# Zero products in two softmax waits, and a later place for constants and convolution inputs in a two-layer decoder step

### What does this kernel compute?

```python
for i in range(DEPTH):                                  # 2 layers, D_MODEL 1024
    mp = adaln(c_prompt, w_ada[i], b_ada[i])            # silu(c) @ w + b, 6 chunks
    ms = adaln(c_sample, w_ada[i], b_ada[i])
    hp = modulate(rmsnorm(xp, g_mix[i]), mp[0], mp[1])
    hs = modulate(rmsnorm(xs, g_mix[i]), ms[0], ms[1])
    # layer 0: indexer-sparse attention with rotary; layer 1: forgetting attention
    op, ... = dsa_prompt(...) if i == 0 else fox_prompt(...)
    os_, ... = dsa_sample(...) if i == 0 else fox_sample(...)   # paged keys and values
    xp, xs = xp + mp[2] * op, xs + ms[2] * os_
    # gated MLP: up, causal convolution of width 3, silu, down
    fp, bp = conv_ffn(modulate(rmsnorm(xp, g_ffn[i]), mp[3], mp[4]), w_up[i], conv_w[i], conv_b[i], w_down[i], zeros)
    fs, bs = conv_ffn(modulate(rmsnorm(xs, g_ffn[i]), ms[3], ms[4]), w_up[i], conv_w[i], conv_b[i], w_down[i], state_conv[i])
    xp, xs = xp + mp[5] * fp, xs + ms[5] * fs
y = rmsnorm(xp, g_final), rmsnorm(xs, g_final)
```

### What does the change do?

Four things. TensorE issues 28 products of zeros into an unread bank ahead of the wait for the exponentials, and 5 ahead of the wait for the transposed probabilities. The constants that begin at `K_ROT` (rotary, masks) and the convolution inputs are issued behind the first `head0` panel, all by SyncE; the constants were behind the fourth `ada0a` panel, and the convolution inputs were issued by ScalarE. The waits for the constants stand now at their first uses. VectorE computes the first gain ahead of the first low half, and the second half of the first panel is split inside the chain of the norm.

```diff
@@ block.sync
             for x in range(8):
                 load_panel(sp, "ada0a", x // 4, x % 4, I["w_ada"][0], 0, KC, x * PC)
-                if x == 3:
-                    sp.dma_start(const[:, K_ROT:K_N], I["const"][:, K_ROT:K_N]).then_inc(S("in_const"), 16)
...
             for j, (c0, cols) in enumerate(((NH * HD, PC), (NH * HD + PC, PC), (IK0, 72), (IQ0, PC), (IQ0 + PC, PC))):
                 load_panel(sp, "head0", 0, j, wa, 0, KC, c0, cols)
+                if j == 0:
+                    for l in range(DEPTH):
+                        sp.dma_start(crow[20 * l:20 * l + 16, :], I["state_conv"][l].rearrange("b w f -> (b w) f")).then_inc(S("in_conv"), 16)
+                        sp.dma_start(crow[20 * l + 16:20 * l + 19, :], I["conv_w"][l]).then_inc(S("in_conv"), 16)
+                        sp.dma_start(crow[20 * l + 19:20 * l + 20, :], I["conv_b"][l:l + 1, :]).then_inc(S("in_conv"), 16)
+                    sp.dma_start(const[:, K_ROT:K_N], I["const"][:, K_ROT:K_N]).then_inc(S("in_const"), 16)
@@ pe_unread
-        def pe_unread(pe, n):
+        def pe_unread(pe, n, bank=2):
             for _ in range(n):
-                pe.matmul(ps[:, 2, 0:PC], zerosR[:, :], zerosR[:, 0:1].to_broadcast([P, PC]), start=True, stop=True)
+                pe.matmul(ps[:, bank, 0:PC], zerosR[:, :], zerosR[:, 0:1].to_broadcast([P, PC]), start=True, stop=True)
@@ act_mod
                     act.activation(hH[:, kc - 1, :], hT[:, kc - 1, :], ACT.Copy).then_inc(S("rms_hi"), 1)
+                if n == 0 and kc == 1:
+                    split_high(act, "head0", 0, 0, 1)
@@ dve_mod
                         .then_inc(S("rms_lo"), 1)
+                if n == 0 and kc == 2:
+                    split_low(dve, "head0", 0, 0, 1)
@@ pe_head
                 if 0 <= u < len(T) and rotates(l, u):
+                    if u == 0:
+                        pe.wait_ge(S("in_const"), 16)
@@ dve_head
+                if t == 0:
+                    dve.wait_ge(S("in_const"), 16)
@@ pe_samp
             ins.then_inc(S("sp_logits"), 1)
+            pe_unread(pe, 28, 3)
 
             pe.wait_ge(S("sp_e"), 2 + 2 * l)
...
             pe.transpose(ps[0:NS, 2, 0:P], pnx, ident).then_inc(S("sp_ptr"), 1)
+            pe_unread(pe, 5, 3)
             pe.wait_ge(S("sp_pts"), 3 + 3 * l)
@@ block.tensor
-            pe.wait_ge(S("in_const"), 16)
             for l in range(DEPTH):
@@ block.scalar
             act.activation(cT[:, :, 0:CC], ps[:, 4, 0:KC * CC].rearrange("p (k c) -> p k c", k=KC), ACT.Silu).then_inc(S("pr_silu"), 1)
-            for l in range(DEPTH):
-                act.dma_start(crow[20 * l:20 * l + 16, :], I["state_conv"][l].rearrange("b w f -> (b w) f")).then_inc(S("in_conv"), 16)
-                act.dma_start(crow[20 * l + 16:20 * l + 19, :], I["conv_w"][l]).then_inc(S("in_conv"), 16)
-                act.dma_start(crow[20 * l + 19:20 * l + 20, :], I["conv_b"][l:l + 1, :]).then_inc(S("in_conv"), 16)
...
                     ada_result(act, x - 1, 5)
-            split_high(act, "head0", 0, 0, 1)
@@ block.vector
-            dve.wait_ge(S("in_const"), 16)
             for l in range(DEPTH):
                 base = l * NADA
                 if l == 0:
-                    split_low(dve, "head0", 0, 0, 0)
                     dve.wait_ge(S("ad_out"), 8)
                 dve_gain(dve, 2 * l, ada[:, base + KC:base + 2 * KC, :], vT[:, 8 * l:8 * l + 8])
                 if l == 0:
-                    split_low(dve, "head0", 0, 0, 1)
+                    split_low(dve, "head0", 0, 0, 0)
                 dve_mod(dve, 2 * l)
```

### What does the profiler show before the change?

One profiled execution on the slowest core, in us unless ns is written; L12 is line 12 of the kernel. 1 busy time (PEld: TensorE's weight loads), 2 busy tenths in 40 slices (PEclk: granted clock), 3 DMA queues, 4 the chain that ended last, 5 costly groups with the idle time before them and its releaser, 6 DMA issues.

```text
span 1577.8 us, 29705 instructions
## 1 busy us (share of the span) xinstructions
PE 1490.2 (94%) x12024; PEld 1318.7 (84%) x12024; DVE 701.2 (44%) x1423; ACT 646.7 (41%) x1182; POOL 216.8 (14%) x320
## 2 busy tenths in 40 slices
PE   6898789998999999999999979998899999999998
PEld 4784477764899999999999877764799999999998
DVE  1536966553363333334353623333364344435444
ACT  4424336662144333334333545563144333325324
POOL 0230622231020000000000533212020000000012
PEclk9798889997999999999999999999999999999999
DMA  9427730036425454545132131035413232222221
GB/s 305 133 89 256 248 134 28 28 110 236 136 81 175 146 183 136 186 133 186 46 128 77 38 138 35 21 134 214 160 62 100 81 106 80 97 89 71 77 72 55
DMA packets 154470, 189.78 MB, mean 120 GB/s; under 512 B 6773, under 2 KB 148381, under 8 KB 150070
## 3 DMA queue, kind: packets, MB, share of 16 engines
q1 hardware_dynamic: 144930, 147.97, 29.1%
q0 software_dynamic: 5504, 36.18, 6.2%
q10 hardware_dynamic: 3936, 4.24, 0.9%
HBM read 183.73 MB, written 4.83 MB: 120 GB/s over the span
## 4 chain that ended last, share of the span: by engine, by line
PE 85%; DVE 6%; DMA 3%; ACT 3%; POOL 2%; issue 2%; ACTq 0%; SPq 0%; DVEq 0%; PEld 0%; POOLq 0%; PEldq 0%
PE ps L551 59%; PE ps L1310 4%; PE ps L1390 2%; PE ps L1378 2%; PE ps L1401 2%; PE ps L577 2%; PE ps L1332 2%; DMA ring<-in_w_ada 1%; PE ps L1691 1%; PE ps L1748 1%; PE ps L657 1%; PE ps L588 1%; DMA ring<-in_w_in_b 1%; DVE wL L535 1%; POOL wL L535 1%
## 5 line engine op out<-in xcount | busy, mean ns | idle before, releaser
L551 PE MATMUL ps<-hH,wH 128*128 128x260 f32 x2608 | 534.1, 286 | 17.9 <-DVEq L422 6.1
L551 PE MATMUL ps<-hH,wL 128*128 128x260 f32 x2608 | 528.6, 285 | 0.0
L551 PE MATMUL ps<-hL,wH 128*128 128x260 f32 x2608 | 527.7, 284 | 0.0
L535 DVE TENSOR_TENSOR wL<-ring,wH 128x1024 fp32r<-128x1024 f32 (+1 forms) x168 | 200.1, 1193 | 526.2 <-ACT wH L529 525.3
L551 PEld LDWEIGHTS ps<-hH,wH 128*128 128x128 f32 x2608 | 405.3, 190 | 27.5 <-issue 12.5
L529 ACT ACTIVATE wH<-ring 128x1024 fp32r<-128x1024 f32 (+1 forms) x182 | 188.0, 1033 | 549.6 <-PE ps L551 530.8
L551 PEld LDWEIGHTS ps<-hH,wL 128*128 128x128 f32 x2608 | 405.2, 190 | 0.0
L551 PEld LDWEIGHTS ps<-hL,wH 128*128 128x128 f32 x2608 | 404.7, 190 | 0.0
L1467 ACT ACTIVATE arena<-arena 128x128 f32<-128x128 f32 (+3 forms) x128 | 72.2, 565 | 86.7 <-DVE arena L1535 74.3
L2021 POOL COPY arena<-arena 128x10 f32 (+1 forms) x44 | 11.0, 249 | 516.5 <-ACT arena L1924 516.5
L1535 DVE CUSTOM_DVE_ANT_0 arena<-ps,const 128x128 f32<-128x128 f32 (+3 forms) x64 | 31.3, 490 | 83.8 <-issue 82.4
(11 more groups left out here) (317 smaller groups left out, 1711.2 us busy)
## 6 DMA issues: line engine op xcount, KB each, us to landing
ring<-in_w_ada SPq DMA_DIRECT2D x48, 1024.0 KB, 7.8
ring<-in_w_up SPq DMA_DIRECT2D x44, 1024.0 KB, 5.1
ring<-in_w_down SPq DMA_DIRECT2D x16, 1024.0 KB, 5.1
ring<-in_w_in_a SPq DMA_DIRECT2D x8, 1024.0 KB, 6.9
ring<-in_w_down SPq DMA_DIRECT2D x8, 768.0 KB, 4.3
ring<-in_w_in_b SPq DMA_DIRECT2D x6, 1024.0 KB, 5.3
ring<-in_w_o_a SPq DMA_DIRECT2D x4, 1024.0 KB, 8.8
ring<-in_w_o_b SPq DMA_DIRECT2D x4, 1024.0 KB, 10.3
```

What stands on the lines that cost most here:

```text
L535: eng.tensor_tensor(wL[:, h, 0:nk, 0:cols], panel_view(s)[:, HK * h:HK * h + nk, 0:cols], wH[:, h, 0:nk, 0:cols].bitcast(F32), ALU.subtrac ...
L551: ins = pe.matmul(ps[:, 2 * p + half, 0:HT], w[:, h, kc, t * P:t * P + P], mov[:, k0 + kc, half * HT:half * HT + HT], start=(first and kc ...
```

### How fast was the old version?

| what | before |
| --- | --- |
| time, median of three | 1579.72 us |
| profiled execution: its time, its span | 1579.58 us, 1577.8 us |
| busy share of TensorE (PE), VectorE (DVE), ScalarE (ACT), GpSimd (POOL) | 94%, 44%, 41%, 14% |
| chain that ended last: PE, DVE, DMA | 85%, 6%, 3% |
| DMA rate and TensorE's granted clock, 40 to 45 us | 348 GB/s, 0.61 |
| the same, 45 to 50 us | 326 GB/s, 0.50 |
| granted clock 376 to 380, 380 to 384, 384 to 388, 388 to 392 us | 0.87, 0.50, 0.50, 0.85 |
| granted clock 1095 to 1100, 1100 to 1105, 1105 to 1110 us | 0.92, 0.50, 0.90 |

### What was predicted before the run?

TensorE's products were taken to bound the kernel nearly everywhere, the change acting where TensorE waits. Start 4, layer 0 4 and layer 1 2.5 us sum to 10.5 us, so about 1569.5 us, range 1564.5 to 1575.5.

### Did it help?

Faster: a run takes 0.58% less time than it did.

The changed kernel takes 1570.12 us (median of five runs, 1566.2 to 1572.0) against 1579.11 us for the kernel before (five runs, 1578.09 to 1580.25). The ratio is 0.9942, with a 95% interval of 0.9932 to 0.9953: 9.0 us or 0.6% faster.

The account below looks back on a forecast made before the run.

Parts of the forecast that it names:

- 4 us at the start: Start of the kernel: modulation panels land earlier, limited then by TensorE's earlier work and freed slots; counted as 4 us.
- 4 us in layer 0: Samples' softmax, layer 0: kept clock gains 2.4 us in 64 products, 0.9 in transposes, 1 in four products; less overrun, 4.
- 2.5 us in layer 1: Samples' softmax, layer 1: with the clock kept by zero products, a gain of 2.5 us.
- The zero products, in place: TensorE's softmax wait of 3.19 us: 28 zero products fill about 3.3 us and keep full clock, gaining 4 and 2.5 us.
- what the held clock gives back: After the samples' softmax: gains of 4 and 2.5 us entered the sum whole; output panels' loads move with the products.
- The constants: Start, DMA queues: every panel queues behind their 1356 KB; with 440 KB of convolution inputs, 1.8 MB or 5.3 us leave.
- the convolution inputs: Start, DMA queues: their 440 KB leave the queue ahead of the panels; two of ScalarE's microseconds spent issuing also go.
- what ends the start: Start: TensorE's own work on earlier panels, and the slots it frees, then limit the panels, so 4 us is counted.
- the way in which the kernel turns slower: Inputs land some 8 us late; zero products at half clock overrun each wait by 2.7 us: about 1584 us, slower 0.04.
- The order around the gain and the splits: First norm: gain ahead of the low half (1.23 us) helps, the second half's split takes about as much back: 0.

### Why the prediction held, and which of its steps missed

The main cause is double, and each half was measured by itself. The zero products keep TensorE's clock at 2.4 GHz through the samples' softmax: alone they took the kernel from 1578.89 to 1575.47 us (ratio 0.9975, interval 0.9965 to 0.9986). The loads moved behind the panels let the first projection begin 5.4 us earlier: with them and without the zero products the kernel took 1574.09 us (0.9972, interval 0.9960 to 0.9985). The product of the two, 0.9947, agrees with the 0.9942 of the whole.

The forecast was 1569.5 us, a gain of 10.5; measured were 1570.12 us and 9.0. Its sum was 4 us at the start, 4 us in layer 0 and 2.5 us in layer 1. That the total came so close is in part luck: the start was put too low and the zero products too high.

- **The zero products, in place: right.** Forecast were gains of 4 and 2.5 us where the softmax waits. The stretch from the close of the logits to the first output product went from 23.2 to 19.1 us in layer 0 and from 21.8 to 19.0 us in layer 1: 4.2 and 2.8 us. The 28 products took 3.30 us, as forecast from the 0.12 us of the large ones, and the first 64 products on the values fell from 6.08 and 5.15 us to 3.66 us in both layers. TensorE's granted clock fell to 0.50 in this work before, behind a wait of 3.19 us, and was 1.00 after. The Trainium skill says the same of the mechanism, in "TensorE: Matmul & The Clock Gate", section "What's actually happening": a throttled clock is the default, and activity releases it. The trace agrees in this place: zero products, whose results nobody reads, kept the clock up.
- **Missed: what the held clock gives back.** The sum took those gains as net. The output projection behind them lost 0.6 us in layer 0 (47.86 to 48.49 us) and 1.3 us in layer 1 (47.73 to 49.02 us). It starts behind an idle TensorE of about 3.1 us, before and after the change, and at once or within a microsecond its products of 260 columns run at half clock, 0.64 us a pair instead of 0.40. That stretch lasted 3.4 us in layer 0 and 3.0 us in layer 1 before, and 4.5 and 5.9 us after the change. With the zero products alone the projections lasted 48.41 and 48.86 us, with everything but them 47.90 and 47.71 us, so the zero products bring it on; why the stretch gets longer is open. Net, they bring some 5 us by the profile (4.2 + 2.8 - 0.6 - 1.3), not 6.5; the timed runs with them alone gave 3.9 us (2.2 to 5.5).
- **The constants: right in kind, and the larger part of the start.** The forecast let every panel queue behind their 1356 KB; they were issued behind the fourth of eight modulation panels, so they could hold up only the panels behind that. The last modulation panel took 9.34 us to land before and 5.3 us after the change. With the constants alone put back among the modulation panels, the first rotary product came 3.1 us later (65.55 instead of 62.41 us).
- **Mis-sized: the convolution inputs.** They were priced by their bytes, 440 KB or 1.3 us at the rate of the panels, and the two microseconds that ScalarE spends issuing them were named and given no price. With these loads alone back at their old place, the first rotary product came 2.2 us later, and the way there was the issuing: the first sums of squares began 1.8 us later and ran at half clock (3.71 instead of 2.02 us), so TensorE was 3.4 us late before it had waited for any panel. The kernel before had the same half-clock stretch (3.66 us) and the kernel with the zero products alone did not (2.02 us), so some 1.7 us of this does not come in every execution. In the queues the loads cost more than their bytes, some 3.0 us of all engines. The page "DMA: Bandwidth & Descriptors" of the Trainium skill, section "Issuing engines are not separate DMA queues", says that loads issued by different engines run on the same 16 DMA engines and interleave. The traces agree: with these inputs on ScalarE's queue, SyncE's queue moved 4.26 MB from 8 to 24 us, and 5.32 MB in the changed kernel. It hardly reached TensorE, which waited 0.59 us for the last modulation panel and for none before it.
- **Missed in part: what ends the start.** The sum had the slots and TensorE's own work limit the panels, and left the late landing of the convolution inputs to the way in which the kernel turns slower, some 8 us behind the first norm result. TensorE's last modulation product came 7.4 us earlier: 3.4 us of that stood already at the first one (23.95 to 20.60 us), and 4.0 us came from the faster landing of the last panel. Of these 7.4 us, 2 were lost again in a wait of 5.78 us for the inputs. They landed at 45.31 us and their products ended at 47.92, while the first normalized chunk was complete at 47.30 us, so the wait alone is worth about half a microsecond. Start to first rotary product gained 5.5 us, against 4 forecast.
- **The order around the gain and the splits: 0 as forecast, but hardly tested.** The change computes the first gain before the first low half of the weights and splits the panel's second half inside the norm. With the old order the first rotary product came at 62.38 us instead of 62.41. In both, the products on the convolution inputs ended last ahead of the first projection product. From the start of the first split, the first normalized chunk came after 4.6 us with the new order and 5.4 with the old, the second after 6.8 and 6.6, which fits the forecast that the one takes back what the other brings.

What stays open: the profiled execution also lost 1.7 us in its last products and gained 0.9 us between the start and layer 0's samples. With those two the steps add up to the difference of the spans: 5.5 + 0.9 + 4.2 - 0.6 + 2.8 - 1.3 - 1.7 = 9.8 us. They are read from one profile of each kernel, and identical work can differ by a microsecond or two between profiles (below), so the 0.9 us may be nothing.

### What carries over to other kernels?

Where TensorE idles a few microseconds for a short chain on other engines and works densely behind it, products of zeros in that wait can buy back the half-clock stretch (4.2 and 2.8 us here), but count the gain at the end of the next dense stage: the next idle gap can take longer to recover from (0.6 and 1.3 us here). A load that nothing needs yet belongs behind those that do. Its price is the engines' time in the trace and not its bytes, and also the time of the engine that issues it, where others wait for that engine (2.0 us of ScalarE here). When one wait is moved, look for the second chain that ends at the same moment: taking the visible wait away (5.78 us here) can bring next to nothing, as the other chain ended about half a microsecond ahead of it.

### What did the hardware show that was not expected?

- The convolution rows are dear for their size: 0.45 MB for 40 partitions, in 80 packets on ScalarE's queue, took 18.5% of the 16 engines' time in 16 us, which is 0.15 MB per us of all engines, while the panels move 0.35. With these rows loaded early, all queues together moved 113 and then 135 GB/s from 16 to 20 us; the changed kernel, which loads them later, moved 349 and 348. Which of rows, packets or partitions makes it was not tried.
- The clock fell where TensorE did not idle. In the final norm's sums (products of one column) and the transposes behind them the granted clock was 0.50 from 1554 to 1556 us in the changed kernel, with TensorE busy throughout. The 40 instructions took 6.3 us in its chain (2.62 + 3.65) against 4.6 us before (2.37 + 2.24). So it was in all four kernels that had the zero products and late loads of either kind, and in none of the other three (before, zero products alone, loads alone), with one profile of each; why is open.
- Identical work differs between executions by a microsecond or two: with the zero products alone, nothing differs from the kernel before until the samples' softmax, yet the first rotary product came 0.95 us later (68.85 us) and the close of the logits 1.8 us earlier (373.74 against 375.58 us).
